# Head sums of squared queries and keys by two f32r matmuls, and the head norm applied in PSUM

### What is the reference?

```python
def rms_norm(x, g):
    xf = x.astype(jnp.float32)
    y = xf * lax.rsqrt(jnp.mean(xf * xf, axis=-1, keepdims=True) + NORM_EPS)
    return (y * g.astype(jnp.float32)).astype(x.dtype)
...
        if i % N_MIXERS == 0:
            w = na_wqkv[j]
            ql, kl, vl = jnp.split((u_lat @ w).reshape(B, L, 3, H, dh), 3, axis=2)
            ql, qc = rms_norm(ql, na_q_gain[j]), rms_norm(qc, na_q_gain[j])
            kl, kc = rms_norm(kl, na_k_gain[j]), rms_norm(kc, na_k_gain[j])
...
def shared_kv(h, kv_norm, w_kv, k_norm):
    k, v = jnp.split(rms_norm_2(h, kv_norm) @ w_kv, 2, axis=-1)
    k = rms_norm_2(k.reshape(bsz, seq, N_HEADS_2, HEAD_DIM_2), k_norm)
```

### What does the change do?

The squares are made twice by ScalarE, rounded to f32r (`sq_hi`) and in f32 (`sq`); VectorE subtracts them to `sq_lo`; the sum is two f32r matmuls with a rounded copy of the block matrix, and stands one group of three matmuls later. The copy of the tile to SBUF falls away: the gain and the root are multiplied onto the tile in its PSUM bank, which is handed back after that. The mean is read from the sum's bank. `k2` and `q2` lose their own functions and take those of the other QK stages; their epsilon comes in by a third f32r matmul of prepared rows. `v1` takes its banks in the other order.

```diff
@@ -61,10 +61,8 @@
 
     n = s.tiles
     c = {"unit": n * s.units}
-    if s.kind == "QK" and s.more.get("late"):
-        c.update(a1=n, a3=n, p2=n, dv=n, a2=n, d2=n)
-    elif s.kind == "QK":
-        c.update(a1=n, d1=n, p2=n, a2=n, d2=n)
+    if s.kind == "QK":
+        c.update(a1=n, sl=n, d1=n, p2=n, a2=n, d2=n)
     elif s.kind == "IN":
         c.update(d1=n)
     elif s.kind == "V":
@@ -195,13 +193,17 @@
         zeros = place("zeros", [P, P])
         sq_at = cursor[0]
         sq = place("sq", [P, 2, TOK])
+        sq_lo = place("sq_lo", [P, 2, TOK], F32R, at=sq_at)
         rs = place("rs", [P, 2, TOK])
         rsn_at = cursor[0]
         rsn = place("rsn", [P, TOK])
         ssum = place("ssum", [P, TOK])
+        tmp_at = cursor[0]
         tmp = place("tmp", [P, 2, TOK])
+        sq_hi = place("sq_hi", [P, 2, TOK], F32R, at=tmp_at)
+        block_r = place("block_r", [P, P], F32R)
         ROOT2 = (ssum, rsn)
-        half_eps = place("half_eps", [P, 1])
+        head_eps = place("head_eps", [P, 1])
         whole_eps = place("whole_eps", [P, 1])
 
 
@@ -222,7 +224,8 @@
         at_ = big + 49152
         prob = place("prob", [P, 4, TOK], at=at_)
         prob_t = place("prob_t", [P, 4, TOK], at=at_ + 8192)
-        late_y2 = place("late_y2", [P, 2, SEQ], at=big + 43008)
+        eps_row = place("eps_row", [P, SEQ], at=big + 43008)
+        eps_r = place("eps_r", [P, SEQ], F32R, at=big + 44032)
         col_v = place("col_v", [P, 4], at=rsn_at + 1024)
         col_y = place("col_y", [P, 4], at=rsn_at + 1056)
         stat = place("stat", [P, 4, 4, 2], at=rsn_at)
...
@@ -335,7 +339,7 @@
             "sq": sem("pe_rows"),
             "conv": sem("dve_conv"),
             "f_lo": sem("dve_hidden_lo"),
-            "g1": sem("dve_gate"), "dv": sem("dve_mean"), "uh": sem("next_hi"), "ul": sem("next_lo"),
+            "g1": sem("dve_gate"), "sl": sem("dve_square_lo"), "uh": sem("next_hi"), "ul": sem("next_lo"),
         }
         act_chain, dve_chain, pool_chain = sem("act_chain"), sem("dve_chain"), sem("pool_chain")
         const_set = sem("const_set")
...
@@ -479,11 +484,15 @@
 
         HANDOVER = {"v0": (("qk0", ("a1", "d1")),), "down0a": (("up0a", ("a1",)),), "up0b": (("down0a", ("d1",)),),
                     "down0b": (("up0b", ("a1",)),), "k1": (("q1", ("a1", "d1")),),
-                    "v1": (("k1", ("a1", "d1")), ("q1", ("a1", "d1"))), "down1a": (("up1a", ("a1",)),),
-                    "up1b": (("down1a", ("d1",)),), "down1b": (("up1b", ("a1",)),), "q2": (("k2", ("a1", "a3")),),
-                    "v2": (("q2", ("a1", "a3")),)}
+                    "v1": (("q1", ("a1", "d1")),), "down1a": (("up1a", ("a1",)),),
+                    "up1b": (("down1a", ("d1",)),), "down1b": (("up1b", ("a1",)),), "q2": (("k2", ("a1", "d1")),),
+                    "v2": (("q2", ("a1", "d1")),)}
 
         MODS_NEEDED = {"mix0": 4, "mlp0": 10, "mix1": 16, "mlp1": 22}
+        def value_bank(s, jj):
+
+            return (jj // 2 + (s.name == "v1")) % 2 * 2
+
...
@@ -711,7 +718,7 @@
                 j = i * body + jj
                 if s.name in HANDOVER and isinstance(j, int) and j < RING:
                     bank_left(s, (s.tile0 + jj) % RING)
-                for n in {"QK": ("a1", "a3") if s.name in LATE else ("a1", "d1"), "IN": ("d1",), "RES": ("d1",), "MLP": ("a1",), "UP": (),
+                for n in {"QK": ("a1", "d1"), "IN": ("d1",), "RES": ("d1",), "MLP": ("a1",), "UP": (),
                           "GLU": ()}[s.kind]:
                     pe.wait_ge(S[n], value(n, s, j - 3))
                 if s.kind in ("UP", "GLU"):
@@ -790,8 +797,8 @@
                             table_mid(s, i * body * s.units + n)
                         if t == 5 and rows is not None:
                             row_total(rows)
-                        if t in (2, 5) and len(sums) > t // 3:
-                            sum_tile(*sums[t // 3])
+                        if t in (3, 6) and len(sums) >= t // 3:
+                            sum_tile(*sums[t // 3 - 1])
                     mm.then_inc(S["unit"], 1)
 
             def value_tile(s, i, jj, body):
...
@@ -824,13 +831,19 @@
 
                 if s.name == "qk0" and j == 0:
                     pe.wait_ge(row_copied, 2)
+                    pe.wait_ge(block_set, 1)
                 if s.name == "k2" and j == 0:
                     pe.wait_ge(n_v, LATE_NORM["kv"] + 1)
-                pe.wait_ge(S["a1"], value("a1", s, j + 1))
-
-                pe.wait_ge(S["a2"], value("a2", s, j - 1))
+                    pe.wait_ge(n_eps, 2)
+                pe.wait_ge(S["sl"], value("sl", s, j + 1))
+
+                pe.wait_ge(S["d1"], value("d1", s, j - 1))
                 b2 = (s.tile0 + j) % 2
-                pe.matmul(SUM_BANKS[b2][:, 0:s.tok], C("block"), sq[:, b2, 0:s.tok], start=True, stop=True).then_inc(S["p2"], 1)
+                dst = SUM_BANKS[b2][:, 0:s.tok]
+                pe.matmul(dst, block_r[:, :], sq_hi[:, b2, 0:s.tok], start=True, stop=False)
+                if s.name in LATE:
+                    pe.matmul(dst, block_r[:, :], eps_r[:, 0:s.tok], start=False, stop=False)
+                pe.matmul(dst, block_r[:, :], sq_lo[:, b2, 0:s.tok], start=False, stop=True).then_inc(S["p2"], 1)
 
             def row_total(name):
 
@@ -1195,13 +1208,9 @@
 
                     act.wait_ge(S["unit"], n_done)
                     act.wait_ge(S["p2"], value("p2", s, j - 1))
+                    A(sq_hi[:, b2, 0:s.tok], bank[:, 0:s.tok], ACT.Square)
                     A(sq[:, b2, 0:s.tok], bank[:, 0:s.tok], ACT.Square).then_inc(S["a1"], 1)
-                    if s.name in LATE:
-                        A(QK_DST[s.name][:, bass.ds(j, 1), 0:s.tok].rearrange("p a t -> p (a t)"), bank[:, 0:s.tok],
-                          ACT.Copy).then_inc(S["a3"], 1)
-                        if j:
-                            late_root(s, j - 1)
-                    elif jj:
+                    if jj:
                         qk_root(s, i, jj - 1, body)
                 elif s.kind == "V":
                     if jj % 2:
...
@@ -1282,15 +1291,6 @@
                       h[:, bass.ds(j, 1), 0:SEQ].rearrange("p a t -> p (a t)"), ACT.Copy,
                       scale=late_gain(name, j)).then_inc(S["uh"], 1)
 
-            def late_root(s, j):
-
-                b2 = (s.tile0 + j) % 2
-                act.wait_ge(S["dv"], value("dv", s, j + 1))
-                act.wait_ge(S["d2"], value("d2", s, j - 1))
-                y = rs[:, b2, 0:s.tok]
-                chain.link(root(y, tmp[:, b2, 0:s.tok]))
-                A(late_y2[:, b2, :], y, ACT.Square).then_inc(S["a2"], 1)
-
             def late_norm(name):
 
                 k = LATE_NORM[name]
@@ -1308,16 +1308,17 @@
 
                 act.wait_ge(S["p2"], value("p2", s, j + 1))
                 act.wait_ge(S["d2"], value("d2", s, j - 1))
-                v, y = tmp[:, b2, 0:s.tok], rs[:, b2, 0:s.tok]
-                chain.link(A(v, (SS, SS2)[b2][:, 0:s.tok], ACT.Identity, bias=half_eps[:, :], scale=-0.5 * INV_HD))
-                chain.link(root(y, v))
-                A(ROOT2[b2][:, 0:s.tok], y, ACT.Square).then_inc(S["a2"], 1)
+                y = rs[:, b2, 0:s.tok]
+                bias = 0.0 if s.name in LATE else head_eps[:, :]
+                chain.link(A(y, SUM_BANKS[b2][:, 0:s.tok], ACT.Ln, bias=bias, scale=INV_HD))
+                chain.link(A(y, y, ACT.Exp, scale=-0.5))
+                A(ROOT2[b2][:, 0:s.tok], y, ACT.Square, scale=(0.5 * INV_HD) ** 0.5).then_inc(S["a2"], 1)
 
             def stage(name):
                 s = ST[name]
                 body = min(4, s.tiles)
                 per = body * s.units
-                n_links = {"QK": 3 * body, "MLP": body}.get(s.kind, 0)
+                n_links = {"QK": 2 * body, "MLP": body}.get(s.kind, 0)
 
                 def one(i, first=False, last=False):
                     for jj in range(body):
...
@@ -1406,6 +1404,7 @@
             for g in range(3):
                 split_unit_at(g)
             silu_row_copy(0)
+            A(block_r[:, :], C("block"), ACT.Copy).then_inc(block_set, 1)
 
             def table_turned(n, ri):
 
...
@@ -1641,19 +1640,14 @@
                 b2 = (s.tile0 + jj) % 2
                 n_done = i * (body * s.units) + (CREDIT + s.unit0 + (jj + 1) * s.units)
                 all_ = slice(0, s.tok)
-                if s.kind == "QK" and s.name in LATE:
-                    if j >= 1:
-                        late_mean(s, j - 1)
-                    if j >= 2:
-                        late_scale(s, j - 2)
-                elif s.kind == "IN":
+                if s.kind == "IN":
                     dve.wait_ge(S["unit"], n_done)
                     TT(u_sc[:, i, :, jj, :], bank[:, 0:SEQ].rearrange("p (c s) -> p s c", s=CH),
                        rsn[:, 0:SEQ].rearrange("p (c s) -> p s c", s=CH), ALU.mult).then_inc(S["d1"], 1)
                 elif s.kind == "QK":
 
                     dve.wait_ge(S["a1"], value("a1", s, j + 1))
```

(73 more changed lines are left out.)

### Where does the old version spend its time?

One profiled execution on the slowest core, in us unless ns is written; L12 is line 12 of the kernel. 1 busy time (PEld: TensorE's weight loads), 2 busy tenths in 40 slices (PEclk: granted clock), 3 DMA queues, 4 the chain that ended last, 5 costly groups with the idle time before them and its releaser, 6 DMA issues.

```text
span 1701.3 us, 32990 instructions
## 1 busy us (share of the span) xinstructions
PE 1627.4 (96%) x12018; PEld 1437.5 (84%) x12018; DVE 1307.7 (77%) x2229; ACT 870.7 (51%) x1505; POOL 104.3 (6%) x174
## 2 busy tenths in 40 slices
PE   6999999999999999889999999799999999899999
PEld 4778766788888888675799999789999999699999
DVE  5899887788768877678677787777887686578874
ACT  4664485344113333556565554255555586555552
POOL 0001120000000023120001212000000000000000
PEclk9999999999999999999999999999999999999999
DMA  9246651345567855340256668635455644055554
GB/s 369 90 138 225 223 143 59 116 161 186 198 198 240 267 169 169 108 141 2 75 193 205 218 197 293 268 107 177 174 185 179 204 153 158 13 171 182 179 197 137
DMA packets 80829, 292.04 MB, mean 172 GB/s; under 512 B 10432, under 2 KB 12224, under 8 KB 78928
## 3 DMA queue, kind: packets, MB, share of 16 engines
q1 hardware_dynamic: 69552, 249.03, 42.8%
q0 software_dynamic: 11168, 41.54, 7.6%
HBM read 270.54 MB, written 18.68 MB: 170 GB/s over the span
## 4 chain that ended last, share of the span: by engine, by line
PE 72%; DVE 18%; issue 4%; ACT 3%; DMA 2%; ACTq 0%; DVEq 0%; SPq 0%; POOLq 0%
PE bank L745 22%; PE bank L746 21%; PE bank L747 21%; DVE stat L2159 2%; DVE w_lo L1614 2%; DVE prob L2178 1%; DVE bank L1626 1%; DVE ada_raw L1627 1%; DVE qk L1809 1%; DMA raw<-weights 1%; PE bank L833 1%; DMA ada_raw<-ada_w 1%; PE bank L957 1%; PE bank L942 1%; DVE tmp L1808 1%
## 5 line engine op out<-in xcount | busy, mean ns | idle before, releaser
L745 PE MATMUL bank<-u_hi,w_hi 128*128 128x256 f32 (+1 forms) x1936 | 612.9, 317 | 15.0 <-DVE u_lo L1989 3.9
L746 PE MATMUL bank<-u_lo,w_hi 128*128 128x256 f32 (+1 forms) x1936 | 597.8, 309 | 0.0
L747 PE MATMUL bank<-u_hi,w_lo 128*128 128x256 f32 (+1 forms) x1936 | 597.7, 309 | 0.0
L1614 DVE TENSOR_TENSOR w_lo<-raw,w_hi 128x1024 fp32r<-128x1024 f32 x372 | 452.0, 1222 | 147.4 <-ACT w_hi L1182 135.0
L1182 ACT ACTIVATE w_hi<-raw 128x1024 fp32r<-128x1024 f32 x360 | 375.5, 1050 | 175.6 <-PE bank L747 147.3
L745 PEld LDWEIGHTS bank<-u_hi,w_hi 128*128 128x128 f32 x1936 | 369.7, 191 | 43.3 <-issue 14.6
L746 PEld LDWEIGHTS bank<-u_lo,w_hi 128*128 128x128 f32 x1936 | 369.9, 191 | 22.0 <-issue 3.8
L747 PEld LDWEIGHTS bank<-u_hi,w_lo 128*128 128x128 f32 x1936 | 369.8, 191 | 18.5
L745 PE MATMUL bank<-hid_hi,w_hi 128*128 128x512 f32 (+1 forms) x512 | 174.1, 340 | 0.0
L747 PE MATMUL bank<-hid_hi,w_lo 128*128 128x512 f32 (+1 forms) x512 | 172.1, 336 | 0.0
L746 PE MATMUL bank<-hid_lo,w_hi 128*128 128x512 f32 (+1 forms) x512 | 172.1, 336 | 0.0
(11 more groups left out here) (319 smaller groups left out, 2310.5 us busy)
## 6 DMA issues: line engine op xcount, KB each, us to landing
raw<-weights SPq DMA_DIRECT2D x372, 512.0 KB, 3.3
ada_raw<-ada_w SPq DMA_DIRECT2D x80, 512.0 KB, 4.3
ada_first<-ada_w SPq DMA_DIRECT2D x16, 512.0 KB, 14.1
bias_sb<-bias_na POOLq DMA_DIRECT2D x16, 256.0 KB, 3.1
toep_dram<-zeros POOLq DMA_DIRECT2D x8, 512.0 KB, 9.0
bat_dram<-bat POOLq DMA_DIRECT2D x16, 256.0 KB, 4.2
ca_dram<-ca POOLq DMA_DIRECT2D x16, 256.0 KB, 3.3
s_bat<-bat_dram POOLq DMA_DIRECT2D x4, 1024.0 KB, 9.6
```

What stands on the lines that cost most here:

```text
L745: pe.matmul(dst, wh, hi[:, kt, xs], start=first, stop=False)
L746: pe.matmul(dst, wh, lo[:, kt, xs], start=False, stop=False)
L747: return pe.matmul(dst, wl, hi[:, kt, xs], start=False, stop=final)
L1614: TT(w_lo[:, slot, :], raw[:, slot, :], w_hi[:, slot, :].bitcast(F32), ALU.subtract).then_inc(S["lo"], 1)
```

### How fast was the old version?

| | before |
|---|---|
| median of 3 runs | 1701.44 us (1701.01 to 1702.19) |
| profiled execution: its time, its span | 1703.41 us, 1701.3 us |
| granted TensorE clock | 0.997 |
| PE / PEld busy | 1627.4 us (96%) / 1437.5 us (84%) |
| DVE / ACT / POOL busy | 1307.7 us (77%) / 870.7 us (51%) / 104.3 us (6%) |
| chain that ended last | PE 72%, DVE 18%, issue 4%, ACT 3%, DMA 2% |
| head sums (L833) | 84 matmul records (two for each sum), 33.3 us busy |
| memory traffic | 170 GB/s over the span |

### Did it help?

Slower: a run takes 1.2% more time than it did.

The changed kernel takes 1723.67 us (1722.60 to 1724.32, four runs) against 1701.82 us for the kernel before, measured beside it: a ratio of 1.0121, 95% interval 1.0108 to 1.0134. It is slower by about 22 us. The profiled execution took 1722.60 us, its span is 1720.5 us (before 1701.3 us).

What follows compares the result with a forecast made beforehand. VectorE, busy 19.46 of 20 us in qk0 with its work unchanged, was taken to hide most of TensorE's saving. The terms -3 - 1 + 3 gave -1 us: 1701 us, range 1694 to 1709.

Steps and rivals of the forecast that it cites:

- TensorE waits on VectorE, and I book -3 us for qk0 and v0.: In qk0 and v0 the sum waits for VectorE's queued subtraction and VectorE's work stays, so only 3 us are gained.
- 0.7 us saved for each wide tile, 12 us in all: At 18 wide tiles, two f32r matmuls of 0.23 us replace a sum of about 1.4 us; most not expected to show.
- -1 us for q1 and k1: In stages q1 and k1 the cheaper sum was booked as a gain of 1 us.
- +3 us for k2 and q2: In k2 and q2 three f32r matmuls are nearly even with the f32 sum, but waits for the subtraction cost 3 us.
- The small wait: In k2 and q2 the subtraction queues behind the weight split: about 0.3 us on some of 16 tiles, up to 5 us.
- Work replaced one for one: VectorE's copy becomes a subtraction and scaling in SBUF becomes scaling in PSUM, so its work stays.
- case for slower: Subtraction 0.3 us late at nearly all 42 tiles, nothing back from VectorE's queue in qk0: near 1709 us; chance of slower 0.28.

### Why was the prediction wrong?

The prediction was 1701 us, in 1694 to 1709, with 0.28 for slower; 1723.67 us was measured.

**The main cause.** TensorE's sum now waits for a VectorE subtraction that stands in VectorE's queue behind several microseconds of work that has nothing to do with it (at the longest wait a weight split and two modulation products, 3.4 us, and before them a scaling and table work). With this wait removed, the low part left out of the sum and the same operations on all engines, the kernel took 1698.92 us: the loss of 22 us and more is this wait. Before, TensorE needed from VectorE in these stages mainly weights three units ahead and banks several tiles later, and the two engines were out of step without cost. Both were nearly full in qk0 (88.3 and 87.2 of 90 us), and VectorE's time from one tile to the next lay anywhere between 3.8 and 8.7 us. With a wait at every tile, a long turn of VectorE stops TensorE, and after it VectorE stands waiting for the squares of a tile that TensorE could not finish: the 3.8 us turns became 5.9 and 6.0 us. In place of the average of the two engines, the stage takes roughly the longer one at each tile. An estimate from the trace before: taking for each of VectorE's 15 turns in qk0 at least the 5.9 us of a TensorE tile gives some 100 us, where 90.9 us were measured before and 103.6 us after. In all qk0 grew by 13.8 us by the two traces, and the other query/key stages by 9.7 us.

**"TensorE waits on VectorE, and I book -3 us for qk0 and v0."** This is the step that failed. The mechanism was named, down to the weight split and the modulation products in the queue, and then given no price: I took it that VectorE's unchanged total work sets the stage's time either way. That total is only a lower bound. In place of -3 us the two traces have +13.8 us for qk0 and +0.2 us for v0, with 14.5 us of waits for the subtraction between 60 and 150 us; one of them alone, before the sum at 76.2 us, took 4.70 us. The price could have been read from VectorE's timeline before, tile by tile, from the stretches between two copies (up to 8.7 us, against some 5.9 us for TensorE's own tile: 24 matmuls at 0.23 us and a sum of 0.47 us).

**0.7 us saved for each wide tile, 12 us in all.** The size was off. The distance of 1.88 us around one f32 sum that it was taken from held more waiting than the 0.3 us taken off; 13 of the 15 sums read in qk0 have 1.32 us. The measured saving is 0.86 - 0.47 = 0.39 us, 7 us for 18 tiles. By the Trainium skill, "FP8 and Floating Point Precision", section "TensorE Precision Notes", an f32 matmul takes four passes through the array. The trace agrees closely: 0.86 us for the f32 sum at 512 columns against 0.23 us for one f32r matmul, a factor of 3.8, so two f32r matmuls can save no more than half.

**-1 us for q1 and k1.** It was +1.0 us in the traces: q1 lost 3.6 us by the same waits. k1 gained 2.6 us: two wide sums make 0.8 us, and the 1.8 us are gone for which the first matmul of v1 waited for VectorE's copy of a tile of k1; the change gives v1 its banks in the other order.

**+3 us for k2 and q2.** It was +8.7 us. The small wait was right: the third sum of each group of four has 0.98 to 1.00 us around it, where one without such a wait has 0.63 us; that is 0.4 us at four of 16 tiles. Missed were the larger ones at the first tile of a group of four, where VectorE scales two tiles before it subtracts (2.3 to 2.8 us around the sum, 0.67 to 1.16 us before), since the change also took away the functions of k2 and q2 that carried the work across the groups. Missed as well were the epsilon rows: the first sum of k2 has 3.48 us around it, 0.71 before. With the f32 sum put back but the rows kept, it still has 3.00 us, and 3.03 us without the wait for the subtraction. VectorE prepares the rows from 1375.83 to 1377.79 us, in that gap, so they are the likely cause; no run had the rest of the change without them. With VectorE subtracting for the first tile of a group before it scales the last one of the group before, in qk0, k2 and q2, the kernel took 1718.83 us.

**Work replaced one for one.** That held: VectorE's busy time grew by 2.2 us in the kernel. And it is why there is little to gain even without the wait: with the sums in f32r and no wait VectorE fills qk0 (87.2 of 90 us), with f32 sums and the scaling in PSUM TensorE fills it (88.7), and the kernel takes 1698.92 and 1699.78 us. The second of these also says that neither scaling in the PSUM bank nor handing the bank back later cost the 22 us.

**The clock** was not in the prediction. In qk0 the granted clock fell to half in three stretches, 13.6 us in all; two began during a wait in a sum (of 4.70 and 2.62 us), the third 1.45 us after one of 2.06 us had ended. It did not fall there in the kernel before, nor with the wait removed. In them some 25 matmuls started 0.43 us apart instead of 0.23 us, about 5 us of TensorE time. In q1 a fourth stretch, of 6.8 us, began during a wait of 2.90 us. How much of all this ends in the kernel's time was not separated: where VectorE is late anyway, a slower TensorE costs nothing.

**Two sums of the prediction.** 1701.44 - 1 is 1700.4 us, not 1701. Its case for slower, 0.3 us late at 42 tiles, is 12.6 us, which taken alone leads to 1714 us and not to 1709. Neither would have reached 1723.67 us: what was too small is the 0.3 us, where the waits measured in qk0 went up to 4.70 us.

### What carries over to other kernels?

Before a side result of a busy engine is put in the path of another engine, list what stands in that engine's queue between two such results, turn by turn, and compare the longest with the slack of the waiting engine; equal totals and an average share prove nothing. When two engines are both nearly full, as here with 88.3 and 87.2 of 90 us, what kept them there was that one could run some tiles ahead of the other; a wait at every tile takes this away. If the dependency must stay, consume the result later: with the sum three groups of matmuls later the kernel took 1712.51 us, 11 of the 22 us back.

### What did the runs show of the hardware?

Not expected: the reach of a single late operation on the clock. With a wait of 4.70 us before a sum (71.5 to 76.2 us) the granted clock was halved for 6.8 us (73.5 to 80.3 us), of which about 4 us lay behind the wait, with the f32r matmuls at 512 columns 0.43 us apart. The length of one wait alone does not tell whether the clock falls: it fell 1.45 us after a wait of 2.06 us had ended, and it stayed at 1.00 through one of 3.34 us, in the kernel that no longer waited for the subtraction. VectorE took 0.69 us for the subtraction at 128x512 with its operands in SBUF and 0.68 us for the copy from PSUM that it replaced; multiplying the gain and root onto the tile took 0.75 us from the PSUM bank and 0.75 us from SBUF. By the Trainium skill, "TensorE: Matmul & The Clock Gate", section "Architectural detail: the array is 16× 32×32, not 1× 128×128", ScalarE and VectorE take their queues strictly in order. The trace agrees: the subtraction at 75.46 us began when the modulation products ended, though ScalarE had finished its squares at 68.2 us.
